# A decoder trunk on one core: where a gate product and one tile's output products stand at the seams of attention

## The chip, the core and the metric

The kernel runs on one core of a Trainium2 chip. Its engines work side by side and wait for each other by semaphores: TensorE (PE) for matrix products and for turns (transposes done as a product with the identity), VectorE (DVE), ScalarE (ACT), GpSimd (POOL), and SyncE (SP), which issues the DMAs. The metric is the device time of one execution in microseconds (us). Before the change it is 873.26 us, the median of 3 runs (872.56 to 873.67).

## What is computed

Two layers over x (1024 tokens, width 1024, float32). The first layer has causal attention with 8 heads from low-rank latents and a state-space branch beside it, each with a gate; both go through one output projection, and a residual and a LayerNorm follow. The second layer is gated linear attention. The change concerns the first layer only. Cut to that:

```python
def even_layer(x, pos, w_in, ..., w_out):
    h = x @ w_in
    cq, ckv, k_rope, g_mla, u, g_s5 = _split(h, EVEN_SPLITS)
    o_mla = mla_attention(cq, ckv, k_rope, pos, ...) * jax.nn.silu(g_mla)
    o_s5 = s5_layer(u, ...) * jax.nn.silu(g_s5)
    return jnp.concatenate([o_mla, o_s5], axis=-1) @ w_out      # 1024 x 768 times 768 x 1024
...
x = layer_norm(DEEPNORM_ALPHA * x + even_layer(x, ...), ln_g[0], ln_b[0])
x = layer_norm(DEEPNORM_ALPHA * x + odd_layer(x, ...), ln_g[1], ln_b[1])
```

## The kernel before, in words

Tokens are worked in 8 tiles of 128. Large float32 products are done as three products of parts: each operand is split in a high part (rounded) and a low part, called the rest here (operand less high part), and high by high, high by low and low by high are added in PSUM. ACT mostly writes the high part, DVE subtracts to get the rest.

**Attention** runs through 64 turns n (the list `heads`). Turns 0 to 31 are query tiles 0 to 3, 8 heads each. Turns 32 (`FIRST`) to 63 are the tile pairs (4, 5) and (6, 7): for each head one turn for each tile of the pair. The generator `attention_steps` writes the order of the steps, and each engine's program runs through it and does its own share of each step, in this order and no other:

- `s` n: PE makes the score of turn n, DVE its negated maximum (L1751), ACT the exponential (L1305), two turns ahead in the part with pairs;
- `pt` n: PE turns the probabilities (L2061), ACT writes the high part (L1355), DVE the rest (L1836);
- `av` n and `OT` i (tiles 0 to 3): value products (L2277); DVE scales a finished tile (L1848, L1850) and multiplies its gate by it (`tile_gated`, L1786); PE turns the gated tile i, DVE copies it back (L1860);
- `pv` m and `gT` j (pairs): value products from turned probabilities (L2298), high part and rest, and the turn of a gate block. After two heads (j) ACT copies half of the result and the gate block out (`output_parts`, L1337, L1338; L1366), DVE adds the halves (`outputs_summed`, L1800, L1801), and POOL multiplies by the gate (L1071);
- `q`, `qT`: query products (L2052) and turns of later tiles in between, which use PSUM bank 6 as `OT` and `gT` do;
- `z0`: the output products of tile 0.

Banks of PSUM are given out by `plan.give` in the order of the same generator; a job claims its bank once the job before it there has been read out. The output products of tile i (`output`, 18 products for each of two halves, L2052) need the tile's high part (`mix_hi_tile` on ACT, L1332 and L1333, after turns 58 and 60 for tiles 0 and 1), its rest (`mix_lo_tile` on DVE, L1807 and L1809) and the split weights.

**After attention** DVE does the last `sums_inverted` (L1792) and `outputs_summed`, and then for each tile i: `layer_norm` (L1526, which takes the product out of PSUM, and L1529 for each half; then L1530; a square root on ACT, L1378; L1534 and L1535), the rest of tile i+2, and the rests of turned rows (L1878). POOL multiplies by the norm's scale and adds its shift, half by half (L1120, L1121). PE does the output products of tile i+1 and then turns tile i's normalised rows (L2061, `x1_turned`). The loads of scale and shift (`ln_gb`) take a place in SBUF that the last pair's sums use, so SP waits for POOL's last gate product first; the loads of query and key weights ahead of them (`wqk_load`, L904) wait for the last value product:

```python
if i == 1:
    plan.filled(sp, ("o_odd", PAIRS - 1))
    wqk_load(0)
    pair_gated(sp, "output", PAIRS - 1)
    for n, w in enumerate((ln_g, ln_b)):
        sp.dma_start(ln_gb[:, n, :], ...)
```

Of the kernel before, what the change touches and what calls it, by code (L numbers as in the profile page):

```python
# [110 lines left out]
def hybrid_trunk(nc, x, x_cols, ln_g, ln_b, even_w_in, pos_cols, vec_cols, s5_rows, s5_skip, mla_w_uq,  # L111
# [28 lines left out]
    with ExitStack() as ctx:  # L140
# [330 lines left out]
        FIRST = len(heads)  # L471
# [32 lines left out]
        def attention_steps():  # L504

            for n, (i, h) in enumerate(heads):
                yield "pt", n
                if n > FIRST and n % 2 == 0:
                    yield "pv", (n - FIRST) // 2 - 1
                if n in TURNS:  # L510
                    yield "qT", TURNS[n]
                if n in QUERIES:
                    yield "q", QUERIES[n]
                if n + 4 in SHORT:
                    yield "s", n + 4
                if n + 2 < len(heads) and n + 2 not in SHORT:
                    yield "s", n + 2
                if 0 < n <= FIRST:
                    yield "av", n - 1
                if n < FIRST and h == 4 and i:  # L520
                    yield "OT", i - 1
                if n == FIRST + 2:
                    yield "OT", 3
                if n in OUTPUT_TURNS:
                    yield "gT", OUTPUT_TURNS.index(n)
            yield "pv", STEPS - 1
            yield "gT", PAIRS - 1
            yield "z0", 0

        for what, n in attention_steps():  # L530
            if what in ("q", "qT"):
# [173 lines left out]
        def bank(*job):  # L705
            return psum[:, plan.bank(job), :]
# [20 lines left out]
        def values_done(engine, n):  # L727

            i, h = heads[n]
            if h == H - 1:  # L730
                plan.filled(engine, ("o", i))
            else:
                engine.wait_ge(pv_done, i * (H - 1) + h + 1)
# [8 lines left out]
        def prob_blocks(n, number, first, blocks):  # L742

            cell = cells[((n - FIRST) // 2 * 2 + first // 4) % 3]
            source = bank("pt", number)[:, 0:blocks * P].rearrange("p (b t) -> p b t", b=blocks)
            return [part[:, 0:blocks, n % 2, :] for part in cell], source
# [756 lines left out]
        def _(vec):  # L1503
# [4 lines left out]
            def serial(ins, signal=None):  # L1508

                step(ins, signal)  # L1510
                step.settle()
# [231 lines left out]
            def queries_turned(n, half):  # L1743
                plan.filled(vec, ("qT", n, half))
                step.frees(vec.tensor_copy(qTt[:, n % 2, 4 * half:4 * half + 4, :],
                                           bank("qT", n, half)[0:QK, :].rearrange("p (h t) -> p h t", h=4)),
                           ("qT", n, half))

            def score_max(n):
                plan.filled(vec, ("s", n))  # L1750
                step(vec.tensor_reduce(negmax[:, n % 4:n % 4 + 1], scores(n)[0], AX_X, ALU.max, negate=True), max_set)  # L1751
# [15 lines left out]
            for k in range(4):  # L1767
                m, n = k // 2, k % 2
# [7 lines left out]
            def sigmoid_gate(k):  # L1776

                m, n = k // 2, k % 2
                s = slice(n * 512, (n + 1) * 512)
                plan.drained(vec, ("glu", m, n))  # L1780
                step(vec.tensor_tensor(gs5[:, m, s], gs5[:, m, s], SGL[:, k, :], ALU.mult), s5_out_set)

            def tile_gated(i):

                tile_ = gate[:, :, i * P:(i + 1) * P]
                step(vec.tensor_tensor(tile_, tile_, rot[:, 0, :].rearrange("p (k c) -> p k c", c=P), ALU.mult), gated)  # L1786

            def sums_inverted(j):

                k, s = j % 4, slice(2 * (j // 4 % 2), 2 * (j // 4 % 2) + 2)  # L1790
                plan.drained(vec, ("s", FIRST + 4 * j + 3))
                step(vec.reciprocal(rinv[:, s, 2 * k:2 * k + 2], rsum[:, s, 2 * k:2 * k + 2]), sums_turned)  # L1792

            def outputs_summed(j):

                plan.drained(vec, ("o_even", j))
                if j >= 2:
                    pair_gated(vec, "output", j - 2)
                src, total = bank("o_odd", j), o_sum[j % 2]
                step(vec.tensor_tensor(total[0:VD, :], src[0:VD, 0:2 * P], o_low[0:VD, :], ALU.add))  # L1800
                step.frees(vec.tensor_tensor(total[VD:P, :], src[VD:P, 2 * P:4 * P], o_low[VD:P, :], ALU.add),  # L1801
                           ("o_odd", j))

            def mix_lo_tile(i):
                cols = slice(i * P, (i + 1) * P)
                vec.wait_ge(mix_hi_set, i + 1)
                step(vec.tensor_tensor(OT_lo[:, :, cols], OT[:, :, cols], mix_hi[i % 2][:, 0:4, :].bitcast(F32),  # L1807
                                       ALU.subtract))
                step(vec.tensor_tensor(gs5_lo[:, :, cols], gs5[:, :, cols], mix_hi[i % 2][:, 4:6, :].bitcast(F32),  # L1809
                                       ALU.subtract), mix_split)  # L1810

            def low_lo(n):
# [3 lines left out]
                                             low_parts[0:2 * GR, s].bitcast(F32), ALU.subtract), ("gk", n))  # L1816

            for what, n in attention_steps():
                if what == "qT":
                    queries_turned(*n)  # L1820
                elif what == "s":
                    score_max(n)
                elif what == "pt":
                    if n in OUTPUT_TURNS:
                        sums_inverted(OUTPUT_TURNS.index(n))
                    for number, first, blocks in pt_jobs[heads[n]]:
                        if n < FIRST:
                            plan.filled(vec, ("pt", number))
                            if n >= 4:
                                values_done(vec, n - 4)  # L1830
                            step.frees(vec.tensor_copy(probT[:, n % 4, 0:blocks * P],
                                                       bank("pt", number)[:, 0:blocks * P]), ("pt", number))
                        else:
                            vec.wait_ge(prob_hi_set, number + 1 - FIRST)
                            (hi, lo), source = prob_blocks(n, number, first, blocks)
                            step.frees(vec.tensor_tensor(lo, source, hi.bitcast(F32), ALU.subtract), ("pt", number))  # L1836
                    if n - 1 in OUTPUT_TURNS:
                        outputs_summed(OUTPUT_TURNS.index(n - 1))
                    if n in (10, 12, 14, 16):
                        sigmoid_gate((n - 10) // 2)  # L1840
                    if n in (59, 61):
                        mix_lo_tile((n - 59) // 2)
                elif what == "av" and heads[n][1] == H - 1:

                    i = heads[n][0]
                    plan.filled(vec, ("o", i))
                    plan.drained(vec, ("s", n))
                    serial(vec.reciprocal(rinv[:, i, :], rsum[:, i, :]))  # L1848
                    o3 = rot[:, 0, :].rearrange("p (h d) -> p h d", h=H)
                    step.frees(vec.tensor_tensor(o3, bank("o", i).rearrange("p (h d) -> p h d", h=H),  # L1850
                                                 rinv[:, i, :].unsqueeze(2).to_broadcast([P, H, VD]), ALU.mult),
                               ("o", i))
                    step.settle()
                elif what == "av" and heads[n][1] == 0 and n:
                    tile_gated(heads[n][0] - 1)
                elif what == "OT":
                    if n == 3:
                        tile_gated(3)
                    plan.filled(vec, ("OT", n))
                    step.frees(vec.tensor_copy(OT[:, :, n * P:(n + 1) * P],  # L1860
                                               bank("OT", n).rearrange("p (k t) -> p k t", k=4)), ("OT", n))
# [629 lines left out]
```

## Time and profile before

| | |
|---|---|
| median of the runs | 873.26 us (872.56 to 873.67, 3 runs) |
| profiled execution | 871.63 us, span 869.9 us |
| PE busy | 825.6 us (95%) |
| DVE, ACT, POOL busy | 68%, 42%, 31% |
| granted clock of TensorE | 0.998 |
| first seam | about 264 to 275 us |
| second seam | about 370 to 395 us |

Times are counted from the span's start. A row of a timeline gives start, duration, engine, line and operation, the written tile before the read ones, and in brackets how long the engine idled before it and which instruction ended that wait. Matmuls are pipelined: a row's duration has the end of the last product in it, and the next product starts before that. "PEld" is the weight load of TensorE, which runs beside its products. Names are without buffer numbers: `OT_lo` is the rest of a tile's attention part and `gs_lo` that of its state-space part, `negmax` the maximum of a score, `o_sum` the sum of a pair's halves, `zn` the normalised rows.

### The profile page before, as it was taken

To read this page: it belongs to the slowest core of one execution; us is meant where nothing else is said; L and a number is where in the kernel's file an instruction comes from. 1 tells how busy PE (TensorE), PEld (TensorE's weight loads), DVE (VectorE), ACT (ScalarE), POOL (GpSimd) and SP (SyncE) were. 2 spreads that over 40 slices of the span, in tenths; PEclk is the share of its full clock that TensorE was granted. 3 is DMA by queue.
4 is the path that set the end of the run, shared out by engine and by line. 5 is a ranking of instruction groups with operands and counts; after the bars stand their busy time and mean duration, and the time that the engine had idled before them with its cause. 6 is when DMAs were issued, how large, how long until landed. Compare 5 with 4: busy or idle time off the path is not lost.

```text
span 869.9 us, 12216 instructions
## 1 busy us (share of the span) xinstructions
PE 825.6 (95%) x4192; PEld 670.0 (77%) x4192; DVE 589.7 (68%) x960; ACT 361.5 (42%) x689; POOL 271.4 (31%) x281
## 2 busy tenths in 40 slices
PE   7998999999998999989999999999799999999996
PEld 5898878667786766678877888887678888888885
DVE  5898698757765777748871453688886677554553
ACT  6341512874325666832232663155234446111220
POOL 2000000526214342308866440017642013332242
PEclk9999999999999999999999999999999999999999
DMA  9101163410000300052224110337333222111111
GB/s 325 54 20 31 49 121 80 71 28 2 1 2 0 122 1 2 1 170 97 98 98 121 49 48 1 109 92 242 106 129 122 74 97 74 44 54 49 49 49 73
DMA packets 40829, 64.20 MB, mean 74 GB/s; under 512 B 8272, under 2 KB 21840, under 8 KB 40752
## 3 DMA queue, kind: packets, MB, share of 16 engines
q1 hardware_dynamic: 40768, 63.42, 24.1%
q8 instruction: 34, 0.56, 0.3%
q14 instruction: 27, 0.22, 0.1%
HBM read 52.33 MB, written 9.44 MB: 71 GB/s over the span
## 4 chain that ended last, share of the span: by engine, by line
PE 46%; DVE 8%; DMA 1%; POOL 1%; ACT 1%; issue 1%; SPq 0%; DVEq 0%; ACTq 0%; POOLq 0%
PE psum L2052 30%; PE psum L2385 14%; PE psum L2061 2%; DVE vg_lo L1919 1%; DVE x_lo_raw L1951 1%; DVE x_hi_raw L1950 1%; DMA ln_gb<-ln_b_dram 1%; DVE zn L1535 1%; DVE stat L1529 1%; DVE zn L1526 1%; DVE x1T_lo L1926 1%; DVE gs_lo L1809 1%; DMA vg_piece<-odd_w_in_dram 1%; DVE x1T_lo L1878 0%; PE psum L2298 0%
## 5 line engine op out<-in xcount | busy, mean ns | idle before, releaser
L2385 PE MATMUL psum<-vg_hi,x1T_hi 128*128 128x512 f32 x208 | 81.6, 393 | 7.0 <-DVE vg_lo L1919 5.7
L2385 PE MATMUL psum<-vg_lo,x1T_hi 128*128 128x512 f32 x208 | 81.0, 389 | 0.0
L2385 PE MATMUL psum<-vg_hi,x1T_lo 128*128 128x512 f32 x208 | 81.0, 389 | 0.0
L2144 PE MATMUL psum<-kT,qTt 96*128 96x512 f32 (+3 forms) x192 | 73.1, 491 | 1.2 <-DVE YT L762 1.2
L1751 DVE TENSOR_REDUCE negmax<-psum 128x1 f32<-128x640 f32 (+5 forms) x64 | 48.5, 758 | 26.3 <-PE psum L2148 24.8
L1305 ACT ACTIVATE prob<-psum,negmax 128x640 f32<-128x640 f32 (+5 forms) x64 | 47.4, 741 | 15.7 <-DVE negmax L1751 7.1
L2385 PEld LDWEIGHTS psum<-vg_hi,x1T_hi 128*128 128x128 f32 x208 | 39.0, 188 | 17.5 <-DVE vg_lo L1919 7.4
L2052 PE MATMUL psum<-w_out_hi,Y1T_hi 128*128 128x512 f32 x128 | 50.5, 395 | 0.0
L2052 PE MATMUL psum<-x1T_hi,wqk_hi 128*128 128x512 f32 x128 | 50.0, 391 | 0.0
L2052 PE MATMUL psum<-w_out_hi,Y1T_lo 128*128 128x512 f32 x128 | 49.9, 390 | 0.0
L2052 PE MATMUL psum<-w_out_lo,Y1T_hi 128*128 128x512 f32 x128 | 49.9, 390 | 0.0
L2052 PE MATMUL psum<-x1T_hi,wqk_lo 128*128 128x512 f32 x128 | 49.9, 390 | 0.0
L2052 PE MATMUL psum<-x1T_lo,wqk_hi 128*128 128x512 f32 x128 | 49.8, 389 | 0.0
L2061 PE MATMUL psum<-ident,prob 128*128 128x128 f32 x288 | 43.1, 277 | 6.0 <-ACT prob L1305 6.0
L1355 ACT ACTIVATE probT_hi<-psum 128x512 fp32r<-128x512 f32 x64 | 33.2, 518 | 36.9 <-PE psum L2061 15.2
L1836 DVE TENSOR_TENSOR probT_lo<-psum,probT_hi 128x512 fp32r<-128x512 f32 x64 | 37.8, 591 | 14.5 <-ACT probT_hi L1355 12.8
L2385 PEld LDWEIGHTS psum<-vg_hi,x1T_lo 128*128 128x128 f32 x208 | 39.0, 188 | 8.2
L2385 PEld LDWEIGHTS psum<-vg_lo,x1T_hi 128*128 128x128 f32 x208 | 39.0, 188 | 8.0
L2144 PEld LDWEIGHTS psum<-kT,qTt 96*128 96x128 f32 x192 | 32.2, 190 | 16.8 <-issue 16.7
L1526 DVE SCALAR_TENSOR_TENSOR SG<-V,psum 128x512 f32<-128x512 f32 x16 | 11.0, 688 | 49.3 <-PE psum L2052 49.3
L1032 POOL MEMSET TT<- 128x2048 f32 x1 | 1.8, 1810 | 134.6 <-PE psum L2061 134.6
L2061 PEld LDWEIGHTS psum<-ident,prob 128*128 128x128 f32 x288 | 32.9, 147 | 13.8 <-ACT prob L1305 12.0
(419 smaller groups left out, 2238.1 us busy)
## 6 DMA issues: line engine op xcount, KB each, us to landing
vg_piece<-odd_w_in_dram SPq DMA_DIRECT2D x60, 256.0 KB, 3.3
x_res<-x_dram SPq DMA_DIRECT2D x8, 512.0 KB, 4.2
wqk_raw<-odd_w_in_dram SPq DMA_DIRECT2D x8, 512.0 KB, 5.1
x_scratch<-zn SPq DMA_DIRECT2D x8, 512.0 KB, 2.9
w_out_raw<-odd_w_out_dram SPq DMA_DIRECT2D x4, 1024.0 KB, 5.0
V<-x_scratch SPq DMA_DIRECT2D x8, 512.0 KB, 4.3
xT_raw<-x_cols_dram SPq DMA_DIRECT2D x7, 512.0 KB, 8.5
out_dram<-SG SPq DMA_DIRECT2D x7, 512.0 KB, 2.9
```

The lines of the kernel that those rows point to most:

```text
L1305: step.frees(act.activation(prob[:, place:place + (i + 1) * P], src, ACT.Exp, bias=negmax[:, n % 4:n % 4 + 1], accum_out=rsum[:, i % 4, h: ...
L1355: step(act.activation(hi, source, ACT.Copy), prob_hi_set)
L1526: step.frees(vec.scalar_tensor_tensor(zt[:, s], res[:, s], ALPHA, bank(job, i, n), ALU.mult, ALU.add), (job, i, n))
L1529: serial(vec.bn_stats(stat[:, 48 + 6 * n:54 + 6 * n], zt[:, s]))
L1535: step(vec.tensor_scalar(zt, zt, stat[:, 0:1], stat[:, 21:22], ALU.subtract, ALU.mult), centred)
L1751: step(vec.tensor_reduce(negmax[:, n % 4:n % 4 + 1], scores(n)[0], AX_X, ALU.max, negate=True), max_set)
L1809: step(vec.tensor_tensor(gs5_lo[:, :, cols], gs5[:, :, cols], mix_hi[i % 2][:, 4:6, :].bitcast(F32), ALU.subtract), mix_split)
L1836: step.frees(vec.tensor_tensor(lo, source, hi.bitcast(F32), ALU.subtract), ("pt", number))
L2052: mm = pe.matmul(out, lhsT, rhs, start=(k == 0), stop=(k == len(pairs) - 1))
L2061: mm = pe.transpose(bank(*job)[0:rows, k * P:k * P + cols], block_in, identity[0:cols, 0:cols])
L2144: mm = pe.matmul(psum[:, slot + part, 0:c1 - c0], qTt[:, i % 2, h, :], kT[:, h, c0:c1], start=True, stop=not diag, skip_group_check=diag)
L2385: mm = pe.matmul(bank(*job), lhsT, rhs, start=(k == 0 and j == 0 and product not in ADDS_TO), stop=(k == 3 and j == len(pairs) - 1), skip_ ...
```

## The change

Two moves; no instruction is added or taken away.

```diff
+            yield "z0", 0
             yield "pv", STEPS - 1
             yield "gT", PAIRS - 1
-            yield "z0", 0
...
-                    if n in (59, 61):
-                        mix_lo_tile((n - 59) // 2)
+                    if n == FIRST + 1:
+                        tile_gated(3)
+                    if n >= 62:
+                        mix_lo_tile(n - 62)
...
                 elif what == "OT":
-                    if n == 3:
-                        tile_gated(3)
                     plan.filled(vec, ("OT", n))
```

The gate product of tile 3 moves on DVE from step `OT` 3 (turn 34) to the end of step `pt` 33. On DVE in the first seam (the first L1751 here is the maximum of score 35, `probT_lo` are the rests of turned probabilities, L1786 is the gate product, L1860 the copy behind the turn):

```order
 L1836 TENSOR_TENSOR probT_lo_92<-psum,probT_hi_91 128x2x128
+L1786 TENSOR_TENSOR gate<-gate,rot 128x4x128
 L1751 TENSOR_REDUCE negmax<-psum 128x1
 L1836 TENSOR_TENSOR probT_lo_94<-psum,probT_hi_93 128x4x128
 L1836 TENSOR_TENSOR probT_lo_90<-psum,probT_hi_89 128x128
 L1751 TENSOR_REDUCE negmax<-psum 128x1
-L1786 TENSOR_TENSOR gate<-gate,rot 128x4x128
 L1860 COPY gate<-psum 128x4x128
```

The gate product passes the maximum of score 35, the two rests of probability 34 and the maximum of score 36, whose row is the second L1751.

The output products of tile 0 move on PE from behind the last gate turn to ahead of the last value products. On PE at the end of attention, from the turns of probability 63 on (`mix_hi_211` is the high part of tile 0; there are 36 rows of L2052 in the moved piece, and `...` stands for the rest of them and of the value products):

```order
 L2061 MATMUL psum<-ident,prob 128x128 x8
+L2052 MATMUL psum<-w_out_hi,mix_hi_211 128x512
+L2052 MATMUL psum<-w_out_lo_220,mix_hi_211 128x512
+L2052 MATMUL psum<-w_out_hi,OT_lo 128x512
...
 L2298 MATMUL psum<-probT_hi_89,V_70 128x256
...
 L2298 MATMUL psum<-probT_lo_92,V_77 128x128
 L2061 MATMUL psum<-ident,gate 128x128 x2
-L2052 MATMUL psum<-w_out_hi,mix_hi_211 128x512
-L2052 MATMUL psum<-w_out_lo_220,mix_hi_211 128x512
-L2052 MATMUL psum<-w_out_hi,OT_lo 128x512
```

The value products of the last two turns and the last gate turn now stand behind the 36 products of tile 0.

The rests of tiles 0 and 1 move on DVE from turns 59 and 61 to turns 62 and 63. On DVE, the last turns of attention as they stand now, from the sums of pair 6 on (`mix_hi_212` is tile 1's high part):

```order
 L1801 TENSOR_TENSOR o_sum_206<-psum,o_low 64x256
 L1751 TENSOR_REDUCE negmax<-psum 128x1
 L1836 TENSOR_TENSOR probT_lo_90<-psum,probT_hi_89 128x4x128
 L1836 TENSOR_TENSOR probT_lo_92<-psum,probT_hi_91 128x3x128
 L1807 TENSOR_TENSOR OT_lo<-gate,mix_hi_211 128x4x128
 L1809 TENSOR_TENSOR gs_lo<-gs_179,mix_hi_211 128x2x128
 L1836 TENSOR_TENSOR probT_lo_90<-psum,probT_hi_89 128x4x128
 L1836 TENSOR_TENSOR probT_lo_92<-psum,probT_hi_91 128x4x128
 L1807 TENSOR_TENSOR OT_lo<-gate,mix_hi_212 128x4x128
 L1809 TENSOR_TENSOR gs_lo<-gs_179,mix_hi_212 128x2x128
 L1792 RECIPROCAL rinv<-rsum 128x2x2
 L1800 TENSOR_TENSOR o_sum_207<-psum,o_low 64x256
```

Before, the two rows with `mix_hi_212` stood between L1801 and the maximum behind it here, and those with `mix_hi_211` two turns further up. L1800 and L1801 of the last pair and the normalisation of tile 0 follow, as before.

## Rows read from the trace of the kernel before

**Rows 1.** Busy time by stretch: us; then PE, PEld, DVE, ACT, POOL; clock, DMA.
```profile
272.00:285.00 13.00, 11.58 (x72) 9.37 (x73) 8.45 (x15) 8.16 (x18) 3.63 (x7) 1.00 0.10 25
360.00:378.00 18.00, 13.68 (x93) 10.74 (x92) 12.72 (x20) 11.00 (x21) 5.70 (x6) 1.00 0.11 38
395.00:412.00 17.00, 17.00 (x84) 14.11 (x83) 13.52 (x21) 4.49 (x9) 13.98 (x11) 1.00 0.37 124
```

**Rows 2.** Timeline of the first seam: start, duration, engine, line, operation [idle before, releaser].
```profile
265.87 0.96 DVE L1751 TENSOR_REDUCE negmax<-psum 128x1 f32<-128x768 f32 x1 [0.51 <-PE psum L2148]
...
271.35 0.83 DVE L1751 TENSOR_REDUCE negmax<-psum 128x1 f32<-128x640 f32 x1 [1.95 <-PE psum L2148]
...
272.21 0.72 DVE L1786 TENSOR_TENSOR gate<-gate,rot 128x512 f32<-128x512 f32 x1
...
272.99 0.65 PE L2061 MATMUL psum<-ident,gate 128*128 128x128 f32 x4 [1.75 <-DVE gate L1786]
...
273.75 0.69 DVE L1860 COPY gate<-psum 128x512 f32<-128x512 f32 x1 [0.82 <-PE psum L2061]
...
274.50 0.44 PE L2052 MATMUL psum<-w_uq_hi,cT_hi 128*128 128x384 f32 x1 [0.20 <-DVE gate L1860]
```

**Rows 3.** Timeline of PE, its longest wait between 276 and 352 us.
```profile
308.99 0.76 PE L2061 MATMUL psum<-ident,prob 128*128 128x128 f32 x5 [0.85 <-ACT prob L1305]
```

**Rows 4.** Timeline of the second seam, around the last turns.
```profile
370.01 0.69 DVE L1807 TENSOR_TENSOR OT_lo<-gate,mix_hi 128x512 fp32r<-128x512 f32 x1
...
370.74 0.42 DVE L1809 TENSOR_TENSOR gs_lo<-gs,mix_hi 128x256 fp32r<-128x256 f32 x1
...
371.20 1.22 DVE L1751 TENSOR_REDUCE negmax<-psum 128x1 f32<-128x1024 f32 x1
...
371.42 0.49 ACT L1355 ACTIVATE probT_hi<-psum 128x384 fp32r<-128x384 f32 x1 [0.71 <-PE psum L2298]
...
372.45 1.28 DVE L1836 TENSOR_TENSOR probT_lo<-psum,probT_hi 128x512 fp32r<-128x512 f32 x2
372.50 1.11 ACT L1305 ACTIVATE prob<-psum,negmax 128x1024 f32<-128x1024 f32 x1 [0.59 <-DVE negmax L1751]
...
373.76 1.10 PE L2061 MATMUL psum<-ident,prob 128*128 128x128 f32 x8 [1.57 <-ACT prob L1305]
...
376.06 0.36 PE L2298 MATMUL psum<-probT_hi,V 128*128 128x256 f32 x1 [1.20 <-DVE probT_lo L1836]
...
378.13 0.48 PE L2052 MATMUL psum<-w_out_hi,mix_hi 128*128 128x512 f32 x1
```

**Rows 5.** Timeline from the sum of the last pair to the first turn of normalised rows.
```profile
380.21 0.43 DVE L1801 TENSOR_TENSOR o_sum<-psum,o_low 64x256 f32<-64x256 f32 x1
...
381.92 0.43 SPq L928 DMA_DIRECT2D ln_gb<-ln_b_dram  x1
...
388.59 1.28 ACT L1378 ACT_TABLE_LOAD   x1 [8.92 <-DVE stat L1530]
...
391.57 1.71 POOL L1120 TENSOR_TENSOR zn<-zn,ln_gb 128x512 f32<-128x512 f32 x1 [10.06 <-DVE zn L1535]
...
392.16 1.39 DVE L1809 TENSOR_TENSOR gs_lo<-gs,mix_hi 128x256 fp32r<-128x256 f32 x1
...
394.76 0.42 PEld L2061 LDWEIGHTS psum<-ident,zn 128*128 128x128 f32 x4 [0.45 <-POOL zn L1121]
```

**Rows 6.** Timeline of DVE: the normalisation of tile 1, first and last operation.
```profile
393.59 0.69 DVE L1526 SCALAR_TENSOR_TENSOR zn<-x_res,psum 128x512 f32<-128x512 f32 x1
...
397.75 0.81 DVE L1535 TENSOR_SCALAR zn<-zn,stat 128x1024 f32<-128x1024 f32 x1
```

**Rows 7.** The tile ln_gb: duration ns min/median/max, first and last start; loads to landing.
```profile
L1120 POOL TENSOR_TENSOR zn<-zn,ln_gb x16: 1287/1295/1738, 391.6 to 456.3; 128x512 f32<-128x512 f32 x16
...
DMA to landing us min/median/max: 4.5/5.8/6.7
```

**Rows 8.** The chain that ended last: start, us, what it went through.
```profile
413.34 0.70 DVE zn L1526
```

## The prediction

> **What bounds the kernel now.** I began with the share of busy time and the slices of the profile page: TensorE (PE) is busy 95% of 869.9 us at a clock that is granted in full, so a gain must come out of a gap on PE, and a loss is a new gap on PE. The table by stretches then gives the two places of the change: between 272 and 285 us PE works 11.58 us of 13.00, and between 360 and 378 us 13.68 of 18.00 [rows 1]. The timeline of these stretches says which wait ends last in each.
>
> At the first seam (scores of query tiles 0 to 3 behind, pairs of tiles ahead) the turn of tile 3's gated output is what stops PE. VectorE (DVE) idles 1.95 us for score 36, takes its maximum at 271.35, and only then makes the gate product (L1786, from 272.21), for which PE had idled 1.75 us [rows 2].
>
> At the second seam (end of attention) PE waits twice: 1.57 us before the turns of the last probabilities at 373.76, for ScalarE's (ACT) exponential, and 1.20 us before the last value products at 376.06, for the rest that DVE subtracts [rows 4]. Behind it PE does the 72 output products of tiles 0 and 1 in one piece from 378.13 and comes to the turn of tile 0's normalised rows at 394.76, and there it waits again, 0.45 us in the weight loads, for GpSimd (POOL) [rows 4, 5]. So the path through the normalisation of tile 0 is already just as late as PE. That row decides the case.
>
> I take all times in the frame of the profile before, and keep the first seam's shift apart, since it moves everything behind it alike.
>
> **First seam: a gain of 1.54 us.** The gate product (0.72 us) goes ahead of the maximum of score 35, at 265.87, before which DVE idled 0.51 us; its input, the scaled tile 3, is made two steps ahead of it. So this maximum comes 0.2 us later. Its reader, ACT's exponential of turn 35, stands behind a copy on ACT that waits for PE far longer, and the rests behind it on DVE meet their own idle time of 1.95 us ahead of score 36 [rows 2]: the 0.2 us are hidden. PE can turn tile 3 at 271.24 (272.99 less the 1.75 of idle time) and goes on with the turns of probability 35. What is late next is the copy L1860, since the query product takes the same PSUM bank: DVE is busy with the maximum of score 36 until 272.18, copies for 0.69 us, and the query product follows at 272.96 instead of 274.50 [rows 2]. That is 1.54 us. Bounds: 1.75 if the copy came first and the whole wait went; 0 if the loop of attention had as long a wait a round later that takes it all. The longest wait on PE from there to 352 us is 0.85 us [rows 3], for an exponential; like the shorter ones it is for a result of the same chain (score, maximum, exponential, turn), which comes earlier with it, and no DMA is on that chain. I take 1.54.
>
> **Second seam, the side that gains: 1.86 us.** The rests for tile 1 (L1807 and L1809: 0.69 and 0.42 us) leave their place behind the sums of pair 6, so the maximum of score 63 starts at 370.01 instead of 371.20. ACT's exponential of it waited 0.59 us only, being held by the copy before it (ends 371.91); it starts 0.56 earlier, and the last turns at 373.20. DVE then does the rests of probability 62 (1.28 us for both; the second part cannot start before 371.91) until 372.6, and the rests for tile 0, now in this place, until 373.75 [rows 4]. PE's eight turns show 1.10 us with their pipelined end, so the next product can start some 0.9 us behind the first turn, at 374.1, and finds the rests done 0.35 us ahead. The 36 output products are half of the piece from 378.13 to 394.76, of which I take off 0.2 for the wait: 8.2 us, so they run until 382.3. The value products after them find their rests long done. The value products and the gate's turn take 2.07 us (376.06 to 378.13 [rows 4]), so tile 1's output products start at 384.45 instead of 386.3: 1.86 us earlier. PE would be at the turn of tile 0's rows at 392.65.
>
> **Second seam, the side that loses.** The value products now end 6.3 us later than before, and with them everything that reads them: ACT's two copies, DVE's sum (380.21 and 0.43 us before: now done at 386.95), POOL's last gate product, SyncE's (SP) two loads of the norm's scale and shift, which it issues only behind that product, and the normalisation of tile 0, which stands behind the sum on DVE. Before, the sum was done at 380.64 [rows 5], and the normalisation waited for tile 0's output products, which ended near 386.4. Now both products are there, and the sum is late. The normalisation of tile 1 shows its length with no wait for a product: 393.59 to 398.56 (397.75 and 0.81), 4.97 us [rows 6]. Tile 0 has the table load on ACT besides, 1.28 us: 386.97 + 4.97 + 1.28 = 393.2, where it was done just ahead of POOL's start at 391.57 [rows 5]. POOL needs it and the two rows of scale and shift. The shift was issued at 381.92, and such loads land 5.8 us after their issue at the median; 6.3 us later that is 394.0 [rows 5, 7]. POOL's two operations on a half took from 391.57 to just before PE's turn at 394.76, 3.1 us; the first of them 1.71 us beside a two-input DVE operation, where the shortest of its kind took 1.29 [rows 5, 7]. From 394.0 they are done at 396.7 with 1.29, and at 397.1 with 1.71. I take 396.75 for the turn on PE: **2.0 us later than before**. The 1.86 us are gone in a wait of about 4.1 us on PE, and 2.0 more.
>
> Behind it PE has no gap (17.00 us busy of 17.00 from 395 to 412 us [rows 1]), and the chain of waits then goes over to DVE, at 413.34 in tile 3, where DVE had waited for PE's product [rows 8]: what is late on PE at 396.75 is late at the end of the stage. DVE's own normalisations of tiles 1 and 2 come 1.9 us late, less than PE's products, so nothing takes it back. Bounds: if POOL is not held by the loads and starts at 393.4, 1.8 us; if the shift takes 6.7 us, the longest of these loads [rows 7], 2.9, and 3.3 with a collision on top.
>
> On that collision the Trainium skill has a rule (SBUF — State Buffer, Who interferes with whom): a VectorE operation with two SBUF inputs and a GpSimd one that reads SBUF use one port pair, and the one that comes second is blocked until the first has finished. The trace bears it out: L1809 took 1.39 us beside POOL [rows 5] and 0.42 with POOL idle [rows 4]. By the rule L1809 of tile 2, due at 393.95, and POOL's first operation, due at 394.0, are a tie: POOL first is the 396.7 above, DVE first makes it 397.1. It also says that the rests for tile 0 in their new place run at 0.42, since POOL is idle there.
>
> **Sum.** -1.54 + 2.0 = +0.5 us on the profiled execution's 871.63, whose span is 869.9: 872.1. The median of the runs shown is 873.26, 1.63 above the profiled one, so the forecast is 873.7. This kernel's runs differ by about 0.1%, and I call no change what lies within 0.2% (1.75 us).
>
> **Rivals.**
> *The fill pays (faster).* If the normalisation of tile 0 were not what PE waits for, both gains would stand: -1.54 - 1.86 = -3.4, 869.9. For it: PE has 4.32 us of gaps between 360 and 378 us [rows 1]. Against it: the wait of 0.45 us at 394.76 exists already, and the sum stands ahead of the normalisation on DVE. It would need the path to be 4 us shorter than I read. A part of it, with 1 us found on the path, stays in my range. 10%.
> *The loads of scale and shift come late (slower).* SP waits for POOL's last gate product, now near 387.8. From the point where the shift lands after 393.4 it, and not DVE, holds POOL, us for us. At 6.7 us and a blocked first operation the turn is at 398.1: +3.3 - 1.54 = +1.8, 875.0. For it: two loads of query and key weights are still issued just ahead of it and share the DMA engines. Against it: the x rows that went before them are out of the way now. 18%.
> *The first seam gives nothing.* The shift is used up by the next waits of the attention loop: +2.0, 875.3. For it: PE waits up to 0.85 us in several rounds [rows 3]. Against it: those waits are for the same chain. 7%.
> *The rests for tile 0 are late for PE.* They have 0.35 us in hand; if L1809 ran beside POOL at 1.39 instead of 0.42 us, they would be 0.6 late: 874.3, within the forecast's range.
>
> **Chances.** The forecast (872.8 to 874.9) has 65%, the three others 10, 18 and 7. Of the forecast's share nearly all is within 0.2% of 873.26 (871.5 to 875.0), of the slow two about half is beyond 875.0. That makes faster 11%, same 70%, slower 19%. The range that holds the time 8 times in 10 runs from 872.2 to 875.4.
>
> **What would show it.** In the timeline after: the gate product L1786 done before the maximum of score 35, and no idle time of 1.7 us before the turn of tile 3; the query product 1.5 us earlier. The last value products about 6 us later against the last turns, with no wait for DVE. A wait of 3.5 to 5 us on PE before the first turn of normalised rows, released by POOL. The distance from the last probability turn to that turn grows from 21.0 us (373.76 to 394.76) to 23.5. I am wrong if that wait is under 2 us, if POOL's first operation starts less than 1.5 us later against the last probability turn than it did, or if PE makes up more than 0.5 us between that turn and the end of the stage of output products.

## The result, and the profile after

The changed kernel takes 875.21 us (median of 16 runs, 874.55 to 877.88), the kernel before 872.95 in the same comparison (16 runs, 870.38 to 875.75). The ratio is 1.0029, 95% interval 1.0020 to 1.0039: slower, and the interval leaves out no change. The forecast was 873.7 us and no change; the time lies inside its range of 872.2 to 875.4, the direction is not the one that it held likeliest.

The profiled execution of the changed kernel took 877.88 us, the slowest of its 16, while the one of the kernel before (871.63) was among its fastest. So the two spans, 876.2 and 869.9, must not be subtracted; I read distances within a stage. The busy times by stretch, which answer to [rows 1] (the columns are the same):

```profile
360.00:378.00 18.00, 15.69 (x94) 12.40 (x93) 11.83 (x19) 10.27 (x19) 5.78 (x6) 1.00 0.18 49
378.00:395.00 17.00, 14.08 (x71) 11.67 (x69) 7.15 (x13) 3.77 (x7) 2.08 (x3) 1.00 0.59 166
395.00:412.00 17.00, 15.45 (x62) 12.72 (x63) 10.29 (x16) 3.28 (x7) 11.99 (x10) 0.80 0.35 122
```

PE lacks 2.31 us of work between 360 and 378 us, where it had lacked 4.32: that gap is partly filled. It now lacks 2.92 us between 378 and 395. And from 395 to 412 us, where it had been busy all the time at full clock, the granted clock is 0.80. That last number is in none of my sums.

The first seam, in the timeline after, against [rows 2]:

```profile
262.71 5.87 POOL L1055 TENSOR_TENSOR V<-V_raw,V 128x512 fp32r<-128x512 f32 x4 [9.68 <-PE psum L2277]
...
265.40 0.69 DVE L1786 TENSOR_TENSOR gate<-gate,rot 128x512 f32<-128x512 f32 x1
...
266.13 0.96 DVE L1751 TENSOR_REDUCE negmax<-psum 128x1 f32<-128x768 f32 x1
...
267.28 0.38 PE L2298 MATMUL psum<-probT_hi,V 128*128 128x256 f32 x1 [0.49 <-POOL V L1055]
...
268.63 0.38 PE L2298 MATMUL psum<-probT_hi,V 128*128 128x256 f32 x1 [0.85 <-POOL V L1055]
...
271.62 0.60 PE L2061 MATMUL psum<-ident,gate 128*128 128x128 f32 x4
...
272.75 0.69 DVE L1860 COPY gate<-psum 128x512 f32<-128x512 f32 x1
...
273.49 0.44 PE L2052 MATMUL psum<-w_uq_hi,cT_hi 128*128 128x384 f32 x1 [0.61 <-DVE gate L1860]
```

The gate product is done at 266.09, before the maximum of score 35, as the order says, and the wait of 1.75 us before the turn of tile 3 is gone. But GpSimd's splitting of values, L1055, takes 5.87 us for its four operations, where it took 5.35, and PE's value products wait for it twice, 0.49 and 0.85 us; before, only the second wait showed on PE. The query product stands at 273.49, not at the 272.96 of the forecast: the seam gives 1.01 us. All later steps keep this 1.01 until 360 us.

The second seam, against [rows 4]:

```profile
372.49 1.09 PE L2061 MATMUL psum<-ident,prob 128*128 128x128 f32 x8 [1.01 <-ACT prob L1305]
372.66 0.43 DVE L1809 TENSOR_TENSOR gs_lo<-gs,mix_hi 128x256 fp32r<-128x256 f32 x1
...
373.34 0.47 PE L2052 MATMUL psum<-w_out_hi,mix_hi 128*128 128x512 f32 x1
...
381.63 0.28 PE L2298 MATMUL psum<-probT_hi,V 128*128 128x256 f32 x1
...
383.64 0.48 PE L2052 MATMUL psum<-w_out_hi,mix_hi 128*128 128x512 f32 x1
...
385.72 0.43 DVE L1801 TENSOR_TENSOR o_sum<-psum,o_low 64x256 f32<-64x256 f32 x1
```

From the last turns to tile 1's first output product it is 11.15 us (372.49 to 383.64); the forecast said 11.25, before it was 12.6. The rests of tile 0 are ready at 373.09, before PE wants them. The sum is done at 386.15, 13.7 us behind the last turns, where the forecast has 13.75. The other side, against [rows 5]:

```profile
387.43 0.43 SPq L928 DMA_DIRECT2D ln_gb<-ln_b_dram  x1
...
391.64 0.81 DVE L1535 TENSOR_SCALAR zn<-zn,stat 128x1024 f32<-128x1024 f32 x1
...
393.89 1.26 POOL L1120 TENSOR_TENSOR zn<-zn,ln_gb 128x512 f32<-128x512 f32 x1 [6.87 <-DMA ln_gb<-ln_b_dram]
...
396.55 1.11 PE L2061 MATMUL psum<-ident,zn 128*128 128x128 f32 x4 [4.47 <-POOL zn L1121]
...
397.89 0.63 PE L2052 MATMUL psum<-w_out_lo,mix_hi 128*128 128x512 f32 x1
...
402.46 0.39 PE L2052 MATMUL psum<-w_out_hi,mix_hi 128*128 128x512 f32 x1
```

DVE finishes tile 0's rows at 392.45, POOL is held until 393.89 by the load of the shift, which landed 6.3 us after its issue, and PE waits 4.47 us for the turn at 396.55: 24.06 us behind the last turns, forecast 23.55, before 21.0. All of this is the loss that was forecast. The row at 397.89 is not: an output product that lasts 0.39 us before and after (402.46) lasts 0.63 here, and the next one starts 0.43 us later instead of 0.23. That is TensorE at 1.2 GHz, the lower of its two levels, behind 4.47 us in which it did nothing. It lasts until about 402.3, and the next turn of rows (tile 1's) stands at 403.85, 7.30 us behind this one, where before it was 4.61 (399.37 less 394.76).

### The profile page after: what moved, and what is told of

It is laid out like the page before. It is cut to its first block, busy times and chain, and to the rows that moved or that the text cites. A ratio compares the mean times of both kernels' runs of the same rounds, so it can differ in the third digit from the quotient of the medians.

```text
span 876.2 us, 12216 instructions
## 1 busy us (share of the span) xinstructions
PE 830.9 (95%) x4192; PEld 674.7 (77%) x4192; DVE 589.0 (67%) x960; ACT 361.4 (41%) x689; POOL 272.6 (31%) x281
## 4 chain that ended last, share of the span: by engine, by line
PE 45%; DVE 8%; DMA 2%; POOL 1%; ACT 1%; issue 1%; SPq 0%; DVEq 0%; ACTq 0%; POOLq 0%
PE psum L2052 29%; PE psum L2385 13%; PE psum L2061 2%; DMA ln_gb<-ln_b_dram 1%; DVE vg_lo L1919 1%; DVE x_lo_raw L1951 1%; DVE x_hi_raw L1950 1%; DVE zn L1535 1%; DVE stat L1529 1%; DVE zn L1526 1%; DVE x1T_lo L1926 1%; DMA vg_piece<-odd_w_in_dram 1%; DVE gs_lo L1809 0%; DVE x1T_lo L1878 0%; PE psum L2298 0%
## 5 line engine op out<-in xcount | busy, mean ns | idle before, releaser
L1751 DVE TENSOR_REDUCE negmax<-psum 128x1 f32<-128x640 f32 (+5 forms) x64 | 48.5, 758 | 26.7 <-PE psum L2148 25.1
L2052 PE MATMUL psum<-w_out_hi,Y1T_hi 128*128 128x512 f32 x128 | 50.5, 395 | 0.0
L2052 PE MATMUL psum<-x1T_hi,wqk_hi 128*128 128x512 f32 x128 | 50.0, 391 | 0.0
L2052 PE MATMUL psum<-w_out_hi,Y1T_lo 128*128 128x512 f32 x128 | 49.9, 390 | 0.0
L2052 PE MATMUL psum<-w_out_lo,Y1T_hi 128*128 128x512 f32 x128 | 49.9, 390 | 0.0
L2052 PE MATMUL psum<-x1T_hi,wqk_lo 128*128 128x512 f32 x128 | 49.9, 390 | 0.0
L2052 PE MATMUL psum<-x1T_lo,wqk_hi 128*128 128x512 f32 x128 | 49.9, 389 | 0.0
L1187 POOL TENSOR_TENSOR SG<-SG,ln_gb 128x1024 f32<-128x1024 f32 x7 | 16.6, 2377 | 85.9 <-DVE SG L1535 85.9
```

Source lines behind the costliest of these rows:

```text
L1187: step(pool.tensor_tensor(z, z, ln_gb[:, 0, :], ALU.mult))
L2052: mm = pe.matmul(out, lhsT, rhs, start=(k == 0), stop=(k == len(pairs) - 1))
```

## Experiments

Each run is compared with runs of the kernel before on the same chip; a ratio is to those, with its 95% interval.

**The changed kernel again, unaltered.**

> The changed kernel once more, unaltered, for a second trace and for its times on the chip of the runs beside it. Theory A (the wait of PE before the first turn of normalised rows, 4.5 us, is followed by about 5 us of TensorE at half its clock, in every execution): the second trace shows the wait and behind it output products at 0.43 us apart instead of 0.23, and the stage ends 4 to 4.5 us later than before. Theory B (the low clock there is an accident of the one execution that was profiled, and the loss is the wait alone): the wait again, the products 0.23 us apart, and the stage ends 1.8 us later. Time: 2 to 3 us over the kernel before under both.

Measured: 875.11 us against 872.32, ratio 1.0030 (1.0016 to 1.0045). Its trace has the wait and the low clock: 0.84 from 395 to 412 us, and 6.69 us from this turn to the next instead of 4.61.

```profile
396.08 1.11 PE L2061 MATMUL psum<-ident,zn 128*128 128x128 f32 x4 [4.40 <-POOL zn L1121]
```

The low clock is no accident of one execution.

**The gate product alone, in turn 33.**

```diff
+                    if n == FIRST + 1:
+                        tile_gated(3)
...
-                    if n == 3:
-                        tile_gated(3)
```

> Only the gate product of tile 3 is moved (turn 33); the output products and the rests of tiles 0 and 1 stay. The trace of the changed kernel shows the first seam 1.01 us shorter, not 1.54, and keeps that to 352 us. Theory: the shift goes through to the end, -1.0 us (ratio 0.9988). Rival (my prediction's size): -1.5 us. Rival (absorbed later): 0.

Measured: 871.85 us against 872.32, ratio 0.9985 (0.9968 to 1.0002). The interval holds -1.0, -1.5 and no change. Its trace shows the same slow GpSimd (5.86 us) and the same two waits on PE, and the seam 1.0 us shorter. By time alone this run does not decide; it leaves the whole loss to the second move.

**The second move alone.**

```diff
+            yield "z0", 0
             yield "pv", STEPS - 1
             yield "gT", PAIRS - 1
-            yield "z0", 0
...
-                    if n in (59, 61):
-                        mix_lo_tile((n - 59) // 2)
+                    if n >= 62:
+                        mix_lo_tile(n - 62)
```

> Only the second move: output products of tile 0 ahead of the last value products, rests of tiles 0 and 1 in turns 62 and 63; the gate product stays where it was. Theory A (wait plus half clock): PE's turn of tile 0's rows comes 2.8 us later than before, and the stage behind it another 2.7: up to +5.4 us. Theory B (wait alone): +2.8 us. Prediction on record for this part: +2.0.

Measured: 877.13 us against 872.32 (8 runs), ratio 1.0043 (1.0023 to 1.0063; 2.0 to 5.5 us). Start, duration and wait on PE, from the last turns over the two turns of tile 0's rows:

```profile
373.24 1.09 PE L2061 MATMUL psum<-ident,prob 128*128 128x128 f32 x8 [1.01 <-ACT prob L1305]
...
397.72 1.12 PE L2061 MATMUL psum<-ident,zn 128*128 128x128 f32 x4 [4.91 <-POOL zn L1121]
...
405.08 0.60 PE L2061 MATMUL psum<-ident,zn 128*128 128x128 f32 x4
```

The wait is 4.91 us, and from one turn to the next it is 7.36 us instead of 4.61: 2.75 us to the low clock. With the first move taken off, the loss grows. Both moves do what they do on their own, and the second carries the loss.

**PE kept at work in its wait.**

```diff
             def x1_turned(i, half):
+                if i == 0 and half == 0:
+                    plan.claim(pe, ("x1T", 0, 0))
+                    for _ in range(17):
+                        pe.matmul(bank("x1T", 0, 0), w_out0_hi[:, 0, 0:P], w_out0_hi[:, 0, 0:512], start=True, stop=True)
                 pe.wait_ge(x1_set, 2 * i + half + 1)
```

> The changed kernel with 17 more products of 128x512 on PE (3.9 us, constant operands, into the bank that the turn of tile 0's rows claims and overwrites), placed right before that turn, in PE's wait of 4.5 us. The wait for GpSimd is the same, but PE does not idle. Theory A (idle time costs the clock): the turn comes at the same time as in the changed kernel, no product behind it runs at half clock, and the stage ends 2.7 us earlier than in the changed kernel where that one shows the low clock; the time is about 2 us over the kernel before or less. Theory B (the low clock is an accident): the time is the changed kernel's, to within 0.3 us. If the 17 products themselves delay the turn, it is by less than 0.3 us.

Measured: 872.45 us against 872.32, ratio 0.9999 (0.9985 to 1.0014). PE's timeline, and the stretch from 395 to 412 us:

```profile
391.42 4.01 PE L2253 MATMUL psum<-w_out_hi 128*128 128x512 f32 x17
395.96 0.66 PE L2061 MATMUL psum<-ident,zn 128*128 128x128 f32 x4 [0.53 <-POOL zn L1121]
...
396.69 0.39 PE L2052 MATMUL psum<-w_out_lo,mix_hi 128*128 128x512 f32 x1
```

```profile
395.00:412.00 17.00, 16.47 (x81) 13.34 (x81) 13.10 (x19) 4.49 (x9) 13.98 (x11) 1.00 0.35 124
```

The turn is as late as in the unaltered kernel beside it (395.96 against 396.08, and 23.95 us behind the last turns against 23.97), but the clock is 1.00 and the product behind it lasts 0.39 us. Seventeen products that compute nothing, into the bank that the turn overwrites, make the kernel 2.7 us faster than the changed kernel beside it (872.45 against 875.11): that is what the low clock costs.

The wait is still there, filled, and its length still counts. PE over both seams, from score 35 to the turn of tile 1's rows, first in the kernel before and then in this one:

```profile
265.54 0.22 PE L2148 MATMUL psum<-causal_bias,ident_b 128*128 128x128 bf16 x1
399.37 0.60 PE L2061 MATMUL psum<-ident,zn 128*128 128x128 f32 x4
...
265.08 0.22 PE L2148 MATMUL psum<-causal_bias,ident_b 128*128 128x128 bf16 x1
400.59 0.60 PE L2061 MATMUL psum<-ident,zn 128*128 128x128 f32 x4
```

That is 133.83 us before and 135.51 here, 1.68 longer at full clock, and the first seam's gain of 1.0 is in it already. That the time is nonetheless no longer than that of the kernel before is taken up under the frame, in the part on why the prediction was wrong.

**The gate product alone, in turn 34.**

```diff
+                    if n == FIRST + 2:
+                        tile_gated(3)
```

> Only the gate product of tile 3 is moved, but one turn later than the change puts it: behind the rests of probability 34, in DVE's idle time of 1.95 us ahead of score 36, when GpSimd has finished splitting the values. Theory P (in its place of the change it blocks GpSimd's value splitting by 0.5 us, and the value products of PE wait for that): here GpSimd's four operations take 5.35 us again and not 5.87, and the query product behind the seam comes at 272.96 against the start of the seam, 1.54 us earlier than before, half a microsecond better than with the gate product in turn 33; time -1.5 us. Rival (the loss of 0.5 us had another cause): -1.0 us, as with turn 33.

Measured: 871.40 us against 873.77, ratio 0.9980 (0.9964 to 0.9996). GpSimd and the query product:

```profile
262.40 5.34 POOL L1055 TENSOR_TENSOR V<-V_raw,V 128x512 fp32r<-128x512 f32 x4 [9.69 <-PE psum L2277]
...
272.65 0.45 PE L2052 MATMUL psum<-w_uq_hi,cT_hi 128*128 128x384 f32 x1 [0.61 <-DVE gate L1860]
```

Score 35 stands 0.31 us earlier in this execution than in the one before (265.23 against 265.54), and the query product 1.85 us earlier: the seam gives 1.54 us, which is the forecast's number, with GpSimd at 5.34 us. The times alone (0.3 to 3.1 us faster) do not tell 1.5 from 1.0; the traces do. Two inputs in SBUF on DVE beside a GpSimd operation that reads SBUF, and one of them waits: that is the rule of the Trainium skill (SBUF — State Buffer, Who interferes with whom) that the prediction used for the second seam and not for the first. The trace agrees: 0.52 us longer with a gate product of 0.69 in it, 0.01 shorter without.

The same trace shows something else, in the second seam, which this kernel has as before. PE's timeline there:

```profile
371.88 1.10 PE L2061 MATMUL psum<-ident,prob 128*128 128x128 f32 x8 [1.57 <-ACT prob L1305]
374.18 0.55 PE L2298 MATMUL psum<-probT_hi,V 128*128 128x256 f32 x1 [1.20 <-DVE probT_lo L1836]
374.53 0.41 PE L2298 MATMUL psum<-probT_lo,V 128*128 128x256 f32 x1
...
377.92 0.78 PE L2052 MATMUL psum<-w_out_hi,mix_hi 128*128 128x512 f32 x1
```

Behind the two waits of 1.57 and 1.20 us the value products stand 0.21 us apart instead of 0.12, and output products last 0.63 us. This seam is the same in the kernel before, so that kernel can have a low clock of its own there. The trace of the gate product in turn 33 has the same two waits at full clock, as the one before has. From the last turns to the turn of tile 1's rows this execution takes 28.28 us and the one of the kernel before 25.61: here the low clock costs 2.67.

**Half of the output products ahead.**

```diff
+            yield "z0", 0          # 18 products, into bank 0
             yield "pv", STEPS - 1
             yield "gT", PAIRS - 1
-            yield "z0", 0
+            yield "z0", 1          # 18 products, into bank 1
```

(the other edits of the change stay)

> The changed kernel, but only the first 18 of tile 0's 36 output products stand ahead of the last value products; the other 18 stay behind the last gate turn. Theory A (the loss is the late sum, and from it the late normalisation and the clock): the value products end 1.4 us later against the last turns than before and not 5.5; DVE's normalisation again waits for PE's product and not for the sum; the turn of tile 0's rows waits under 1 us, no product runs at half clock, and the time is 2 us under the kernel before (ratio 0.9976), 4 to 5 us under the changed kernel. Rival (any product ahead of the value products costs): between the kernel before and the changed kernel, +0.5 us.

Measured: 869.78 us against 873.77, ratio 0.9953 (0.9936 to 0.9970). The timeline around it:

```profile
375.06 1.09 PE L2061 MATMUL psum<-ident,prob 128*128 128x128 f32 x8 [1.00 <-ACT prob L1305]
...
384.19 0.43 DVE L1801 TENSOR_TENSOR o_sum<-psum,o_low 64x256 f32<-64x256 f32 x1
...
386.62 0.69 DVE L1526 SCALAR_TENSOR_TENSOR zn<-x_res,psum 128x512 f32<-128x512 f32 x1 [0.48 <-PE psum L2052]
...
392.40 1.29 POOL L1120 TENSOR_TENSOR zn<-zn,ln_gb 128x512 f32<-128x512 f32 x1 [6.91 <-DMA ln_gb<-ln_b_dram]
...
395.11 0.66 PE L2061 MATMUL psum<-ident,zn 128*128 128x128 f32 x4 [0.47 <-POOL zn L1121]
```

DVE's sum is done at 384.62, 9.6 us behind the last turns instead of 13.7, and DVE then waits for PE again (0.48 us before its second half). PE waits 0.47 us for the turn, at 20.05 us behind the last turns where it was 21.00 before, and the clock stays at 1.00. The gap of the last turns is filled, and PE's next need is not put off. The time fell by 4.1 us, where the theory above had 2; the part on why the prediction was wrong comes back to that.

**The loads of scale and shift first.**

```diff
                 if i == 1:
-                    plan.filled(sp, ("o_odd", PAIRS - 1))
-                    wqk_load(0)
                     pair_gated(sp, "output", PAIRS - 1)
                     for n, w in enumerate((ln_g, ln_b)):
                         sp.dma_start(ln_gb[:, n, :], ...)
+                    plan.filled(sp, ("o_odd", PAIRS - 1))
+                    wqk_load(0)
```

> The changed kernel, with SP's two loads of the norm's scale and shift ahead of the two loads of query and key weights instead of behind them. In the changed kernel POOL starts 1.4 us after DVE is done with tile 0, held by the shift's load, which landed 6.5 us after its issue. Theory: alone on the DMA engines it lands in under 5 us, POOL is held by DVE again, the turn on PE comes 1.3 us earlier, and PE's wait shrinks from 4.4 to 3.1 us; whether 3.1 us still cost the clock I do not know: time 1.3 us under the changed kernel if they do, 4 us under it if not. Rival: the load's time does not depend on the weights ahead of it, and nothing changes.

Measured: 875.29 us against 873.77, ratio 1.0027 (1.0008 to 1.0046), no measurable difference from the changed kernel. The load's issue, POOL's start and the two turns:

```profile
387.83 0.43 SPq L926 DMA_DIRECT2D ln_gb<-ln_b_dram  x1
...
393.23 1.47 POOL L1120 TENSOR_TENSOR zn<-zn,ln_gb 128x512 f32<-128x512 f32 x1 [5.80 <-DMA ln_gb<-ln_b_dram]
...
396.16 0.66 PE L2061 MATMUL psum<-ident,zn 128*128 128x128 f32 x4 [3.67 <-POOL zn L1121]
...
402.38 0.60 PE L2061 MATMUL psum<-ident,zn 128*128 128x128 f32 x4
```

The shift landed 5.3 us after its issue instead of 6.3, and the turn came 0.8 us earlier against the last turns (23.24 us instead of 24.06), not 1.3, since POOL still waited for the load. POOL's first operation also ran beside DVE's L1809 here and took 1.47 us, where in the changed kernel L1809 (0.42 us from 393.21) was done before POOL began. PE's wait of 3.67 us still costs the clock: 6.22 us to the next turn instead of 4.61.

**The rests alone.**

```diff
-                    if n in (59, 61):
-                        mix_lo_tile((n - 59) // 2)
+                    if n >= 62:
+                        mix_lo_tile(n - 62)
```

> Only the rests of tiles 0 and 1 are moved to turns 62 and 63; gate product and output products stay as before. Theory: the maximum of score 63 comes 1.1 us earlier against the turn before, the exponential and the last turns 0.3 to 0.6, and that is all that the time gets: -0.3 to -0.6 us. Rival: the rests of tile 1 now stand between the last rests and the sum of the last pair, but there DVE idled 2.9 us, so no loss; if it were lost, +0.5.

Measured: 872.84 us against 873.77, ratio 0.9994 (0.9979 to 1.0010): nothing measurable. In the trace the wait before the last turns falls from 1.57 to 1.01 us, and a new one of 0.70 us stands before the last gate turn, which waits for GpSimd's scaling behind the later DVE steps. The turn of tile 0's rows comes 21.92 us behind the last turns instead of 21.00, so by the trace the edit costs 0.7 us net; the interval holds that and the expected gain. The first seam, which is that of the kernel before here, shows a low clock in this trace, behind the wait for the gate product (the stretch from 272 to 278 us has a granted clock of 0.72):

```profile
273.12 0.66 PE L2061 MATMUL psum<-ident,gate 128*128 128x128 f32 x4 [1.75 <-DVE gate L1786]
```

The kernel before and the second move alone have the same wait of 1.75 us and 1.00 behind it.

**The three useful edits together.** Half ahead, gate product in turn 34, loads of scale and shift first; and the same with the loads in their old order.

> Three edits that the runs so far point to, together: 18 of tile 0's output products ahead of the last value products (18 behind), the gate product of tile 3 one turn later (turn 34, when GpSimd is done with the values), and the loads of the norm's scale and shift ahead of those of the query and key weights. The half alone, with the gate product in turn 33, had a ratio of 0.9953. Theory: the gate product's place gives 0.5 us more; with half the products PE waits 0.47 us for GpSimd, which waits for the shift's load, so the order of the loads can give 0.5 us at most. Time 0.5 to 1 us under the half alone, ratio 0.994 to 0.995. Rival: both are below what can be measured, ratio 0.9953.

> As the run beside it, with the loads in their old order: half of the output products ahead, gate product in turn 34. Theory: between the half with the gate product in turn 33 (0.9953) and the run beside it; PE's wait before the turn of tile 0's rows is 0.5 to 1 us, and GpSimd is released by the shift's load. Rival: the order of the loads changes nothing, both have the same time.

Measured: 868.21 us and 868.98 against 873.43, ratios 0.9939 (0.9919 to 0.9959) and 0.9946 (0.9927 to 0.9965), 6 runs each. This beats both kernels. The difference between the two is inside their intervals, but the traces tell them apart: in the first PE's turn waits in the weight load only, 0.45 us as in the kernel before, and POOL is held by DVE and not by the load:

```profile
371.10 1.09 PE L2061 MATMUL psum<-ident,prob 128*128 128x128 f32 x8 [1.01 <-ACT prob L1305]
...
387.51 1.71 POOL L1120 TENSOR_TENSOR zn<-zn,ln_gb 128x512 f32<-128x512 f32 x1 [5.98 <-DVE zn L1535]
...
390.70 0.65 PE L2061 MATMUL psum<-ident,zn 128*128 128x128 f32 x4
```

The turn comes 19.6 us behind the last turns; with the old order of loads 20.05, with a wait of 0.47 us.

## Why the prediction was wrong

*The step that failed is the second seam's losing side:* it gave PE a wait of about 4.1 us and counted it as 4.1 us of time. It has no term for what TensorE does after such a wait. Measured: a wait of 4.4 to 4.9 us, then 4.5 to 5.9 us of work at 1.2 GHz, which cost 2.1 to 2.75 us. Kept at work in the same wait, the changed kernel is 2.7 us faster. The sum with the three terms put right: +0.5, 0.5 for the first seam, 0.5 for the load (both below) and 2.1 to 2.7 for the clock make +3.6 to +4.2; the medians of the two comparisons say 2.3 and 2.8. The sum is some 1.4 us too high, and it is so by the same 1.4 for the kernel with PE kept at work (+0.1 measured, +1.5 by this sum). For them see the frame, below.

*The first seam* was forecast at 1.54 and gave 1.01. "It costs nothing" was the faulty sentence: I checked what the gate product delays on DVE and not what it delays on GpSimd, which was splitting values at that moment, with PE waiting for them. In turn 34 it gives 1.54.

*The gaining side* was right in its sum (11.25 us forecast, 11.15 measured from the last turns to tile 1's products). (Its last step is off by 0.08: 382.3 and 2.07 make 384.37, not 384.45.) Its first term was too large: the last exponential starts 0.26 us earlier and not 0.56, since the copy before it on ACT came 0.3 us later, behind value products whose weight load had waited for DVE's sum of pair 6 (L1801); in the frame of the profile before, that sum came 0.36 us later.

*The late normalisation* was right in its path and nearly in its size: the sum, the 4.97 + 1.28 us of normalisation, the place where it meets PE. The load took 6.3 us, not 5.8, so POOL starts 21.4 us behind the last turns and not 20.8; that is the 0.5 us by which the turn is later than forecast. This was the mechanism of the rival "late loads", at 0.5 of its 1.35 us.

*That nothing is made up behind it* was right: the turn of tile 1's rows and the end of the stage are 4.48 and 4.4 us later than before in the two profiled executions.

*The frame* was wrong as well. I took the profiled execution before for typical. Its mean granted clock is 0.998; over 66 executions of that kernel beside the experiments the mean is 0.9935; the 22 at 0.992 or less take 875.4 us at the median, the 18 at 0.996 or more 871.6. A part of that clock costs nothing. All eleven other traces have the lower level once in the second layer, between 606 and 626 us; only this one has not. From 610 to 620 us, in the kernel before and with the gate product in turn 33:

```profile
610.00:620.00 10.00, 7.29 (x30) 5.40 (x31) 9.72 (x9) 1.26 (x2) 7.81 (x5) 1.00 0.04 15
610.00:620.00 10.00, 7.95 (x28) 6.07 (x27) 9.72 (x9) 1.20 (x2) 7.20 (x5) 0.83 0.00 0
```

DVE is the busy engine there (9.72 us of 10.00) and PE has room; from the turn of tile 1's rows to the end the nine traces that show the lower level nowhere else on that way but in the last 6 us, as all do, take 469.9 to 471.2 us, this one 470.5.

The part that costs stands at the seams, and my trace of the kernel before shows it at neither. Set PE's distance over both seams (133.83 us before) against the times:

| kernel | distance, us | time by the ratio, us |
|---|---|---|
| gate product in turn 33 | -1.00 | -1.3 |
| gate product in turn 34 | -1.57 without its low clock of 2.67 | -1.7 |
| changed, PE kept at work | +1.68 | -0.1 |
| half ahead | -2.31 | -4.1 |
| half ahead, turn 34, loads first | -3.16 | -5.3 |
| half ahead, turn 34 | -2.72 | -4.7 |

In the first two, which leave the gap of the last turns as it was, the two columns agree within 0.3 us. In the four that fill it and show the full clock from 360 to 412 us, the time is 1.8 to 2.1 us better than the distance. Each interval is 1.3 to 1.7 us wide to either side, but all four say the same. Their mean granted clock is 0.996 over 36 executions, of which one is at 0.993 or below; that of the kernel before is 0.9935, with 32 of 66 at or below it. So the fill took away a loss that I did not count either: the low clock that the kernel before has in that gap in part of its executions. At the 2.67 us that it cost in the one trace that has it, it would have to be there in about two executions of three (an estimate, 1.8 by 2.67); of the three traces with this gap one has it. Where the changed kernel's own 1.4 us come from is argued in this way, and not shown by a run.

*The chances* do not follow from their own terms: 65%, with half of the slow rivals' 25% below 875.0, makes same 77% and slower 12%, where the prediction says 70 and 19.

The rival in which the fill pays was right in kind and missed its condition: it pays if what stands behind the value products is not delayed past PE's next need, which half of the products do.

## What to carry to other kernels

Work moved into a gap on PE pushes back what it passes; follow that up to the place where PE next waits for it before counting the gap as won, and move only as much as fits the gap (18 products where 36 lost). A wait of several us on PE costs more than its length, by the products at half clock behind it (2.1 to 2.75 us here), and a forecast that makes such a wait needs a term for them. A wait that is already there may cost the same in some executions and not in others, so one profiled execution can hide what filling it is worth. Before an operation on VectorE is called free, look at what GpSimd does at that moment and who waits for it.

## What the runs showed of the hardware

- Products of 128x512 stand 0.227 us apart at the full clock and 0.427 behind a wait of 4.47 us, until 5.7 us after its end. Behind waits of 3.67, 4.40 and 4.91 us the next 4.6 us of work took 6.22, 6.69 and 7.36. In one execution 1.57 and 1.20 us of waiting, 1.2 us of work apart, had the same effect; in two other traces (the kernel before, the gate product in turn 33) they had none. Behind a wait of 1.75 us the clock was 0.72 over 272 to 278 us in one trace and 1.00 in two others.
- Seventeen products in a wait of PE that was otherwise idle for 4.4 us kept the granted clock at 1.00, and the time was 2.7 us shorter. In the second layer a clock of 0.83 over 610 to 620 us, where PE was busy 7.95 us of 10.00, cost nothing that the traces show.
- Four GpSimd operations with two inputs in SBUF took 5.35 us, and 5.87 when VectorE did one such operation of 0.69 us meanwhile (5.34 to 5.36 in five other traces without it in that place, 5.86 or 5.87 in five others with it).
- The same 512 KB load of the shift to 128 partitions landed after 5.2 and 5.3 us where it was issued ahead of two weight loads, and after 5.7 to 6.8 behind them.
